# Seven block products in place of eight for the down projection of a ConvFFN trunk

## What was changed

For the first three batches of each layer, two of the three token groups (the pair, of equal width) go through Strassen's scheme: a slab's two output chunks, its two halves of six input chunks and the two token groups form a 2 x 2 by 2 x 2 block product, computed with seven block products of six matmuls each instead of eight. The products M1 to M7 take seven PSUM banks. Five sums of token blocks (T1, T3, T4, T6, T7) are made once per batch, two on GpSimd and three on VectorE, T3 and T4 in place in H. Five sums of weight blocks are made per slab: W1 (two blocks) on VectorE, W2 (two blocks) and W3 on GpSimd. VectorE adds the products to xT in six updates, each of two blocks through a skewed access pattern, where it had four updates of one block. The third group goes on as before. The scale and bias that the layer norm leaves to be applied to the residual are applied for the pair by ScalarE during the first batch. The second halves' last two groups become equal (371 and 371 columns). The descriptor scratch of dynamic DMAs is set to 4096 bytes, and PSUM is declared as one tensor.

```diff
+        mid = (512 + nt) // 2
+        g0 = [(128, 512), (512, mid), (mid, nt)]
         g1 = [(256, 512)] + g0[1:]
-        return Geo(h, nm, h + nm, nt, 128, 0, [g0, g1], g0 + [(0, 128)], [[(0, 512)] + g0[1:], [(128, 512)] + g0[1:]])
+        return Geo(h, nm, h + nm, nt, 128, 0, [g0, g1], g0 + [(0, 128)], [[(0, 512)] + g0[1:], [(128, 512)] + g0[1:]], (1, 2), 0)
     g = [(256, 640), (640, 1024), (1024, nt)]
-    return Geo(h, nm, h + nm, nt, 256, 248, [g, g], g, [g, g])
+    return Geo(h, nm, h + nm, nt, 256, 248, [g, g], g, [g, g], (0, 1), 2)
...
+KB = 6
+FREE = (14, 10, 14)
+PRODUCTS = (("M3", 2), ("M2", 3), ("M4", 1), ("M5", 0), ("M7", 4), ("M6", 5), ("M1", 6))
...
+    def down_block(l, b, i):
+        sl = get(("dn", l, b, i))
+        for name, bank in PRODUCTS:
+            key = ("sm", l, b, i, name)
+            step("smm", key=key, l=l, b=b, u=i, j=name, slab=sl, bank=bank, free=bank_free.get(bank))
+            if name == "M2":
+                step("comb", l=l, b=b, u=i, j="off1")
+            elif name == "M4":
+                step("comb", l=l, b=b, u=i, j="dg1")
+            elif name == "M5":
+                step("comb", l=l, b=b, u=i, j="off2")
+                step("comb", l=l, b=b, u=i, j="dg2")
+                if i < 7:
+                    weight_sums(l, b, i + 1, ["W1"])
+            elif name == "M6":
+                step("comb", l=l, b=b, u=i, j="dg3")
+                if i < 7:
+                    weight_sums(l, b, i + 1, ["W2"])
+            elif name == "M1":
+                step("comb", l=l, b=b, u=i, j="dg4")
+                if i < 7:
+                    weight_sums(l, b, i + 1, ["W3"])
+        for bank, last in ((2, "dg1"), (3, "dg2"), (1, "off2"), (0, "dg2"), (4, "dg3"), (5, "dg3"), (6, "dg4")):
+            bank_free[bank] = (K.vev, (last, l, b, i))
+        gi = geo.REST
+        lo, hi = GRP[l][gi]
+        for mi, bank in ((0, 7), (1, 0)):
+            m = 2 * i + mi
+            key = ("dn", l, b, m, gi)
+            step("dn", key=key, slab=sl, mcol=mi, lo=lo, hi=hi, bank=bank, free=bank_free.get(bank), l=l, b=b, t=m, gi=gi)
+            bank_free[bank] = (K.vev, key)
+            slab_done[sl.slot] = (K.tile, key)
+            tick()
+        release()
...
+                if b == 0:
+                    for c in range(2 * (p - jj), 2 * (p - jj) + 2):
+                        for gi in geo.PAIR:
+                            step("pre", l=l, j=c, gi=gi)
             if b < 3:
                 sample_ffn(l, b)
             else:
                 defer(8, lambda: sample_ffn(l, 3))
             ahead = 0
             if b < 3:
+                token_sums(l, b, ["T6", "T1"])
                 for p in range(2):
                     sl = get(("up", l, PR0[b + 1] + p))
                     for gi in range(3):
                         up(l, b + 1, p, sl, gi)
+                        if p == 0:
+                            token_sums(l, b, (["T7"], ["T4"], ["T3"])[gi])
+                        elif gi == 0:
+                            weight_sums(l, b, 0, ["W1", "W2", "W3"])
                     release()
                 ahead = 2
                 for i in range(8):
-                    sl = get(("dn", l, b, i))
-                    for mi in range(2):
-                        m = 2 * i + mi
-                        for gi, (lo, hi) in enumerate(G):
-                            key = ("dn", l, b, m, gi)
-                            tile("dn", key, sl, mi, lo, hi, (K.vev, key), l=l, b=b, t=m, gi=gi)
-                            tick()
-                    release()
+                    down_block(l, b, i)
...
+    def skew(self, l, i, off):
+
+        (lo0, hi0), (lo1, _) = self.pair(l)
+        at = 2 * i * XW + (lo1 if off else lo0) - self.geo.BASE
+        return bass.AP(self.M.xT[:, :, :].tensor, at, [[NCH * XW, 128], [XW + (lo0 - lo1 if off else lo1 - lo0), 2], [1, hi0 - lo0]])
...
+    def w1(self, b):
+        return self.M.H[:, FREE[b]:FREE[b] + 2, :].rearrange("p c n -> p (c n)")[:, 0:2 * KB * 128].rearrange("p (k c) -> p k c", k=KB)
+
+    def w2(self):
+        return self.M.rstd[:, :, :].bitcast(BF16).rearrange("p h (k c) -> p h k c", k=KB)
+
+    def w3(self):
+        return self.M.rden[:, :].bitcast(BF16)[:, 0:KB * 128].rearrange("p (k c) -> p k c", k=KB)
...
+        elif s.kind == "smm":
+            b, i, sl = s.b, s.u, s.slab
+            (lo0, hi0), (lo1, hi1) = core.pair(l)
+            n = hi0 - lo0
+            if s.free is not None:
+                w.wait_ge(*s.free)
+            for k in range(KB):
+                k1, k2 = SLOTS[b][k], SLOTS[b][KB + k]
+                if s.j == "M3":
+                    w.wait_ge(*core.slab_ready(sl, k))
+                    w.wait_ge(K.vev, ("T3", l, b))
+                    lhsT, rhs = core.weights(sl, k, 0, 128), core.H(k1, lo1, hi1)
+                elif s.j == "M2":
+                    w.wait_ge(K.vev, ("W1", l, b, i))
+                    w.wait_ge(K.vev, ("h", l, b, k, core.geo.PAIR[0]))
+                    lhsT, rhs = core.w1(b)[:, k, 128:256], core.H(k1, lo0, hi0)
+                elif s.j == "M4":
+                    w.wait_ge(*core.slab_ready(sl, KB + k))
+                    w.wait_ge(K.vev, ("T4", l, b))
+                    lhsT, rhs = core.weights(sl, KB + k, 128, 128), core.H(k2, lo0, hi0)
+                elif s.j == "M5":
+                    w.wait_ge(K.vev, ("W1", l, b, i))
+                    w.wait_ge(K.vev, ("h", l, b, KB + k, core.geo.PAIR[1]))
+                    w.wait_ge(K.vev, ("sffn", l, b))
+                    lhsT, rhs = core.w1(b)[:, k, 0:128], core.H(k2, lo1, hi1)
+                elif s.j == "M7":
+                    w.wait_ge(K.gws, ("W2", l, b, i))
+                    w.wait_ge(K.vev, ("T7", l, b))
+                    lhsT, rhs = core.w2()[:, 1, k, :], core.tsum("T7", l, k, 1)[:, 0, :]
+                elif s.j == "M6":
+                    w.wait_ge(K.gws, ("W2", l, b, i))
+                    w.wait_ge(K.gts, ("T6", l, b))
+                    lhsT, rhs = core.w2()[:, 0, k, :], core.tsum("T6", l, k, 1)[:, 0, :]
+                else:
+                    w.wait_ge(K.gws, ("W3", l, b, i))
+                    w.wait_ge(K.gts, ("T1", l, b))
+                    lhsT, rhs = core.w3()[:, k, :], core.tsum("T1", l, k, 1)[:, 0, :]
+                mm = e.matmul(PSB[s.bank][:, 0:n], lhsT=lhsT, rhs=rhs, start=(k == 0), stop=(k == KB - 1))
...
+        elif s.kind == "pre":
+            lo, hi = core.geo.GRP[l][s.gi]
+            xt = core.xT(s.j, lo, hi)
+            w.wait_ge(K.vev, "lna")
+            w.wait_ge(K.aln, ("aff", l, 0, s.gi, s.j))
+            e.activation(out=xt, in_=xt, func=AF.Identity, scale=core.lna(l, s.j, 0),
+                         bias=core.lna(l, s.j, 1)).then_inc(*K.aln.did(("pre", l, s.gi, s.j)))
...
+        elif s.kind == "tsum" and s.j in ("T7", "T4", "T3"):
+            b = s.b
+            w.wait_ge(K.vev, ("h", l, b, 2 * KB - 1, geo.PAIR[1]))
+            w.wait_ge(K.vev, ("sffn", l, b))
+            if s.j == "T4":
+                w.wait_ge(K.vev, ("T7", l, b))
+                w.wait_ge(K.gts, ("T6", l, b))
+            elif s.j == "T3":
+                w.wait_ge(K.gts, ("T6", l, b))
+            for at, n in core.runs(b):
+                b11, b12, b21, b22 = (core.half_h(l, b, kh, g, at, n) for kh in range(2) for g in range(2))
+                if s.j == "T7":
+                    ts = e.scalar_tensor_tensor(out=core.tsum("T7", l, at, n), in0=b21, scalar=-1.0, in1=b22, op0=ALU.mult, op1=ALU.subtract)
+                elif s.j == "T4":
+                    ts = e.tensor_tensor(out=b21, in0=b21, in1=b11, op=ALU.subtract)
+                else:
+                    ts = e.tensor_tensor(out=b12, in0=b12, in1=b22, op=ALU.subtract)
...
+        elif s.kind == "wsum" and s.j == "W1":
+            b, i = s.b, s.u
+            w.wait_ge(*core.slab_ready(s.slab, 0))
+            w.wait_ge(*core.slab_ready(s.slab, KB))
+            if i:
+                w.wait_ge(K.tile, ("sm", l, b, i - 1, "M5"))
+            e.tensor_tensor(out=core.w1(b), in0=core.slab_half(s.slab, 0), in1=core.slab_half(s.slab, 1),
+                            op=ALU.add).then_inc(*K.vev.did(("W1", l, b, i)))
+        elif s.kind == "comb":
+            b, i = s.b, s.u
+            after = {"off1": "M2", "dg1": "M4", "off2": "M5", "dg2": "M5", "dg3": "M6", "dg4": "M1"}[s.j]
+            before = {"off2": "off1", "dg2": "dg1", "dg3": "dg2", "dg4": "dg3"}.get(s.j)
+            w.wait_ge(K.tile, ("sm", l, b, i, after))
+            if before is not None:
+                w.wait_ge(K.vev, (before, l, b, i))
+            elif b:
+                w.wait_ge(K.vev, ("dg4", l, b - 1, i))
+            else:
+                for gi in geo.PAIR:
+                    for c in (2 * i, 2 * i + 1):
+                        w.wait_ge(K.aln, ("pre", l, gi, c))
+            xt = core.skew(l, i, s.j[0] == "o")
+            n = xt.shape[2]
+            if s.j == "off1":
```

(104 more changed lines are left out.)

## What the kernel has to compute

```python
def _layer(x, ...):                       # two layers
    z = x @ w_in                          # 2048 -> 3584
    ...                                   # attention, gated convolution, pooling -> mix
    x = _ln(DEEPNORM_ALPHA * x + mix, ln1_g, ln1_b)
    up_ext = jnp.concatenate([ffn_prev, x @ w_up], 1)     # 2048 -> 2 x 5632
    hc = _dwconv3(up_ext, ffn_conv_w)
    g, val = jnp.split(hc, 2, -1)
    f = (jax.nn.silu(g) * val) @ w_down   # 5632 -> 2048
    x = _ln(DEEPNORM_ALPHA * x + f, ln2_g, ln2_b)
```

## Baseline

| | before |
|---|---|
| time, median of 3 runs | 2792.74 us (2792.02 to 2793.68) |
| span of the profiled execution, slowest core (core 7) | 2792.5 us |
| spans of the 8 cores | 2783.7 to 2792.5 us |
| mean granted TensorE clock of the cores | 0.991 to 0.995 |
| TensorE busy | 2707.8 us (97%) |
| VectorE busy | 1455.1 us (52%) |
| ScalarE busy | 929.7 us (33%) |
| GpSimd busy | 515.8 us (18%) |
| share of the chain of waits: TensorE | 91% |
| share of the chain: products of line 770 (up and input projections) | 57% |
| share of the chain: products of line 827 (down projection) | 22% |

### One profiled run, no edit

The page is one execution under the profiler, slowest core; times in us unless marked ns, Lnnn a source line. Parts: engine busy times, 40 slices in busy tenths (PEclk is TensorE's granted clock), DMA queues, the critical chain, the costliest instruction groups (busy, mean ns, idle before and its releaser), DMA issues.

```text
span 2792.5 us, 51201 instructions; the slowest of 8 cores (2783.7 to 2792.5 us)
## 1 busy us (share of the span) xinstructions
PE 2707.8 (97%) x18428; PEld 1719.5 (62%) x18428; DVE 1455.1 (52%) x3221; ACT 929.7 (33%) x1984; POOL 515.8 (18%) x774
## 2 busy tenths in 40 slices
PE   5999999999999999999999999999999999999996
PEld 2655655666666666666655656756666666666663
DVE  0276448655355535543563574576544553554456
ACT  0476117332033103310354673173311330331136
POOL 1131036100000000000054301261000001000026
PEclk9999999999999999999999999999999999999998
DMA  9722723434433343334329425435444435444432
GB/s 130 138 45 48 201 46 62 91 66 78 80 69 72 58 84 62 71 58 83 70 39 225 82 51 163 84 62 91 75 93 90 82 62 91 76 73 73 90 71 118
DMA packets 81826, 237.72 MB, mean 85 GB/s; under 512 B 11386, under 2 KB 25986, under 8 KB 81026
## 3 DMA queue, kind: packets, MB, share of 16 engines
q0 software_dynamic: 63200, 191.02, 39.0%
q1 hardware_dynamic: 18370, 43.33, 4.7%
HBM read 407.56 MB, written 20.19 MB: 153 GB/s over the span
## 4 chain that ended last, share of the span: by engine, by line
PE 91%; ACT 2%; DVE 2%; issue 2%; DMA 2%; POOL 0%; ACTq 0%; DVEq 0%; POOLq 0%
PE ps L770 57%; PE ps L827 22%; PE ps L806 4%; PE ps L815 4%; PE ps L785 1%; DMA X<-xg 1%; PE ps L864 1%; PE ps L889 1%; PE ps L845 1%; PE ps L895 0%; ACT X L1067 0%; DMA slab<-w_in 0%; ACT xT L1074 0%; PE ps L941 0%; ACT xT L1081 0%
## 5 line engine op out<-in xcount | busy, mean ns | idle before, releaser
L770 PE MATMUL ps<-X,slab 128*128 128x386 bf16 (+6 forms) x10944 | 1690.2, 315 | 44.8 <-DMA slab<-w_in 24.1
L770 PEld LDWEIGHTS ps<-X,slab 128*128 128x128 bf16 x10944 | 1058.9, 97 | 659.7 <-issue 80.4
L827 PE MATMUL ps<-H,slab 128*128 128x384 bf16 (+2 forms) x4224 | 640.1, 313 | 1.4 <-DVE xT L1267 1.4
L1012 ACT ACTIVATE scr<-ps,fcw_s 128x384 f32<-128x384 f32 (+2 forms) x528 | 291.9, 554 | 1030.9 <-PE ps L770 1030.2
L827 PEld LDWEIGHTS ps<-H,slab 128*128 128x128 bf16 x4224 | 409.5, 97 | 226.3 <-issue 5.9
L1293 DVE SCALAR_TENSOR_TENSOR scr<-ps,fcw_s,scr 128x384 f32<-128x384 f32 (+2 forms) x528 | 307.8, 583 | 360.0 <-ACT scr L1012 350.4
L1296 DVE SCALAR_TENSOR_TENSOR scr<-ps,fcw_s,scr 128x384 f32<-128x384 f32 (+2 forms) x528 | 308.7, 585 | 56.1 <-DVE scr L1293 1.4
L1429 POOL DMA_DIRECT2D slab<-w_up x88 | 47.2, 536 | 920.0 <-PE ps L770 683.9
L1303 DVE TENSOR_TENSOR H<-scr 128x384 bf16<-128x384 f32 (+2 forms) x264 | 142.4, 539 | 98.7 <-ACT scr L1030 69.3
L1040 ACT ACTIVATE scr<-xT 128x384 bf16<-128x384 f32 (+2 forms) x192 | 93.9, 496 | 205.5 <-DVE xT L1246 88.3
L1475 POOL TENSOR_TENSOR H<-H,xT 128x384 f32<-128x384 f32 (+2 forms) x168 | 147.0, 875 | 33.0 <-DVE xT L1267 8.8
(11 more groups left out here) (178 smaller groups left out, 1459.8 us busy)
## 6 DMA issues: line engine op xcount, KB each, us to landing
slab<-w_up POOLq DMA_DIRECT2D x176, 512.0 KB, 7.2
slab<-w_dn POOLq DMA_DIRECT2D x96, 384.0 KB, 5.9
slab<-w_in POOLq DMA_DIRECT2D x56, 512.0 KB, 9.3
slab<-w_o POOLq DMA_DIRECT2D x32, 512.0 KB, 8.0
xT<-xr SPq DMA_DIRECT2D x16, 563.0 KB, 17.6
slab<-w_dl POOLq DMA_DIRECT2D x16, 512.0 KB, 6.8
xT<-spill SPq DMA_DIRECT2D x16, 499.0 KB, 13.7
xT<-gtab SPq DMA_DIRECT2D x4, 1024.0 KB, 14.1
```

The lines of the kernel that those rows point to most:

```text
L770: mm = e.matmul(PSB[s.bank][:, 0:n], lhsT=core.weights(s.slab, k, s.mcol * 128, 128), rhs=core.X(k, s.lo, s.hi), start=(k == 0), stop=(k = ...
L827: mm = e.matmul(PSB[s.bank][:, 0:n], lhsT=core.weights(s.slab, i, s.mcol * 128, 128), rhs=core.H(c, s.lo, s.hi), start=(i == 0), stop=(i = ...
L1012: e.activation(out=M.scr[s.buf][:, 0:m], in_=PSB[s.bank][:, 0:m], func=AF.Copy, scale=core.fcw(l, PR0[s.b] + s.j + s.t * NPAIR, 0)).then_i ...
```

## Timing with the edit

Slower: a run takes 1.2% more time than it did.

The changed kernel took 2828.51 us (median of 4 runs) against 2793.21 us before: ratio 1.0125, 95% interval 1.0108 to 1.0141, so 1.25% slower. The profiled execution after took 2827.17 us, and its slowest core, core 7 again, spans 2825.6 us.

A forecast was written before the change was run, and what follows sets the result against it. The prediction took TensorE as the bound, busy 10.00 of 10.00 us in the down projection. From 2792.7 us it took 46 us for fewer products and added 3 us for batch starts and odd waits: 2750 us, range 2743 to 2772.

The forecast's parts named there:

- six products fewer in a slab: Down projection: 42 products replace 48 of a slab's 72, saving 6 x 159 ns, 0.95 us a slab, 46 us in all.
- An update of 742 columns: VectorE in a down slab: six updates of 742 columns, 0.93 us each, 5.6 us in all.
- GpSimd's weight sums of a slab: GpSimd in a down slab: 2304 columns of weight sums at 2.5 ns a column take 5.7 us.
- VectorE's weight sum: VectorE in a down slab: a sum of 1536 columns at the rate of the updates takes 1.75 us.
- both engines fit beside TensorE: Down slab: VectorE's added 8.4 us and GpSimd's 6.8 us with load issues fit beside a block of 10.5 us.
- The rival named for slower: Down slabs: GpSimd's sums take twice as long, 12.5 us a slab, giving about 2841 us; chance of slower 0.06.
- the token sums run under two up pairs, where VectorE has room for three sums of about 2.6 us: Up pairs: the token sums run under two of them, where VectorE has room for three of about 2.6 us.
- 3 us allowed for the starts of batches: Whole kernel: 3 us added to the time for starts of batches and odd waits.
- several us between the release of each sum's buffer and its use: Sums: each has several us between the release of its buffer and its use.
- the columns stay equal in sum: Second halves' last two groups: 371 columns instead of 384 and 358 on the slowest core, equal in sum; no cost counted.

## Looking back

### Why the prediction failed

The prediction was 2750 us (2743 to 2772), with 0.91 on faster; the kernel took 2828.5 us, 1.25% more than before. On the slowest core, core 7, 73 us were lost at the batch starts where 3 were allowed, 43 us were won where 46 were counted, and 3 us came outside: 70 + 3 + 3 = 76 us above the forecast. In what follows a batch start is the two pairs of up tiles behind a batch and the first slab of down products; T1, T3, T4, T6 and T7 are the sums of token blocks, W1, W2 and W3 those of weight blocks, H is the ring of activations.

**What held.** The prediction counted six products fewer in a slab, 0.95 us; measured on core 7, a slab fell from 11.45 to 10.53 us in layer 0 and from 10.16 to 9.25 us in layer 1, 44 us over 48 slabs against 46 forecast. An update of 742 columns was put at 0.93 us and takes 0.925. GpSimd's weight sums of a slab were put at 5.7 us and take 3.72 + 1.63 = 5.35; that is close partly by luck, since the price came from sums in f32, and the first of the two takes 3.09 us where VectorE leaves it alone. VectorE's weight sum was put at 1.75 us, at the rate of the f32 updates, and takes 0.95. In the steady part of a batch both engines fit beside TensorE, which is still busy 10.00 of 10.00 us at granted clock 1.00. The rival named for slower, that GpSimd's weight sums take so long that they set the length of a slab, did not happen, though the measured time came near the 2841 us given for it.

**The step that failed: "the token sums run under two up pairs, where VectorE has room for three sums of about 2.6 us", with 3 us allowed for the starts of batches.** VectorE did have room for the work: with two more sums on it the kernel got faster. But the batch starts cost 73 us on core 7: its six stretches of two up pairs and eight slabs took 722.6 us, where pairs and slabs like those away from the batch starts would add up to 649.3 us. The main cause of the measured outcome is that GpSimd's sums held up VectorE's operations with two inputs in SBUF. VectorE's sum T7 took 6.67 us beside GpSimd's token sums and ended 2.34 us after them, about as long as it takes undisturbed; when GpSimd's two token sums were moved to VectorE, and its first weight sums behind them, T7 took 2.47 us in the same place and the kernel 2798.5 us, 30 us less, though VectorE had more work. That edit also ended a hold of 4.98 us on a writing of H in two batches of layer 1, so the 30 us stand for both. The prediction added the work of each engine and found room on each; it never asked whether the two could run at the same time.

In the Trainium skill, "SBUF — State Buffer", section "Who interferes with whom", a VectorE instruction with two SBUF inputs contends with a GpSimd instruction that reads SBUF, and in the section "SBUF: two separate sides" the one that starts first keeps the pair of ports for the whole instruction while the other fully blocks. By that rule T7 stands until GpSimd's sum ends, and a VectorE operation with PSUM as one of its two inputs does not; the trace agrees: T7 and writings of H (both inputs in SBUF) were stretched from 2.47 to 6.67 us and from 0.55 to 4.98 us, while of the updates of xT out of PSUM in the changed kernel the 93 that ran beside a GpSimd sum averaged 924 ns and the other 195 averaged 926 ns.

**How a hold of 4.2 us costs TensorE nearly 7.** VectorE evicts the up tiles too, and their ring has four PSUM banks. While T7 stood, no bank came free and TensorE stood for 3.80 us; then its granted clock was 0.50 (1.2 GHz) for 6 us. That is 3.8 us of idling and about 3 us lost by half speed for one operation that was 4.2 us too long. In the other five batches the wait was 3.80 to 5.09 us, and the half clock behind it lasted 3 to 6 us. Behind waits of 1.19 to 1.23 us in first slabs, in the fastest kernel told of below (2776.0 us), the clock stayed at 1.00.

**A second step that was missed: the banks.** The prediction named several us between the release of each sum's buffer and its use, and looked at no PSUM bank across the seam between up tiles and products. In layer 0 the first product M3 takes the very bank of the last up tile and waits for its whole eviction, 3.50 to 4.50 us on the slowest core. With the products' banks renumbered alone the kernel took 2809.6 us, 19 us less than the changed kernel; on top of the moved token sums the new numbers gave 7 us.

**The rest of the 73 us is again the first cause, and VectorE's backlog.** With the token sums moved and the banks renumbered together the kernel took 2791.8 us, equal to before (ratio 0.9993). There the last writing of H in the up pairs took 3.14 instead of 0.54 us beside GpSimd's weight sum for the second slab. Letting that one sum start about 1.1 us later, behind it, gave 2776.0 us, ratio 0.9937 to the kernel before: the block products pay, by 0.6%, once the seams are clear. What then remains on core 7, 671.4 against 649.3 us, shows as waits of about 2 us in the up pairs and in two first slabs of layer 1 and of 1.2 us in the first slabs of layer 0; that they come from VectorE's own added work is argued from VectorE being their releaser, directly or through a short ScalarE copy behind it, and not shown by an edit. Placing the third group's tiles first in the first slab, to give VectorE less to evict there, made it worse (2785.9 us): their banks were needed again after two products, and TensorE waited 2.11 instead of 1.23 us. An arrangement that removes this rest was not found.

**A term that was left out: "the columns stay equal in sum".** The prediction put the equal split of the second halves at nothing. Made alone in the kernel before, it cost 8 us (2802.0 us, ratio 1.0028), of which 4.4 us are up pairs of 15.40 instead of 15.35 us and 1.9 us the slabs. The columns are as many; the time is not the same. Why 371 and 371 columns take longer than 384 and 358 is open.

**What was not shown.** The smaller descriptor scratch was never tried alone. The slab loads' times to landing hardly moved (7.2 to 7.1 us for up slabs, 5.9 us both for down slabs), so nothing points at it.

### What to carry to other kernels

When work is moved to GpSimd beside a busy VectorE, list the VectorE operations that read two tensors from SBUF and place GpSimd's operations where none of them runs; adding up each engine's busy time does not show this, and one operation held for 4 us can cost TensorE 7. When a new stage takes PSUM banks by name, look which bank the last tile of the stage before it used, and start with the others. A change that cuts TensorE's work is priced by the steady part and by each seam: here the slabs won 44 us and six batch starts lost 73.

### What the runs showed of the hardware

- A GpSimd sum of 2226 bf16 columns took 3.9 us, and 4.7 us the one behind it, at whose start VectorE was writing H (8.58 us for the two); VectorE's takes 1.32 us. The work that was put on GpSimd to spare VectorE would have cost VectorE less (2.64 us) than the hold that it caused (4.2 us).
- The hold goes both ways. In the steady slabs VectorE's weight sum W1 (0.95 us) starts 0.19 us ahead of GpSimd's W2, as in the line below, and W2 takes 3.72 us instead of the 3.09 that it takes where no such operation overlaps its start. It costs nothing there, as TensorE does not wait for either.

```profile
730.17 0.95 DVE L1428 TENSOR_TENSOR H<-slab 128x1536 bf16<-128x1536 bf16 x1
```

- Behind a GpSimd sum a second one can follow before the VectorE operation that waits: a writing of H stood 4.98 us through two sums of 3.10 and 1.64 us. In another place one of 1.45 us got in between two of them.
- VectorE's sum with a scalar (T7, `scalar_tensor_tensor`) takes 2.47 us for 2226 bf16 columns, its plain sums of operands of the same size 1.32 us.
- After a wait of TensorE of 3.80 us the granted clock was 0.50 for about 6 us; after one of 1.23 us it stayed at 1.00. With the third group's tiles first, a wait of 2.18 us in the second batch was followed by 0.51, and one of 2.11 us in the first batch by 1.00. What decides between the two is not told by these runs; that a long wait can cost nearly twice its length is.
